# Meta keys as 16 rows at the end of the band, and head-by-head accumulation: a change to a two-layer hybrid encoder on one core

## What was changed

The change has five parts. (1) In group A the band stands first and the meta keys are 16 columns at its end. The logits have 400, 272 or 144 columns and not 512, 384 or 256; the zeroing of PSUM is gone; the meta block is transposed from 16 columns into 16 rows; ACT copies it out with a second instruction; and its product with the values has K = 16 and stands last. (2) In group B the ninth product has K = 16. (3) In group C the loop over heads is outside and the loop over direction inside. (4) Units of the meta tile are copied with 16 rows. (5) `GE_SLOTS` is 4.

```diff
-GE_SLOTS = 3
+GE_SLOTS = 4
...
-BAND_W = 512 + 384 + 256
+BAND_W = 400 + 272 + 144
...
@@ group C, output of a tile
-                first = True
-                for d, slot in enumerate((QF_, QB_)):
-                    if t == (MT, REAL - 1)[d]:
-                        continue
-                    for hh in range(2):
-                        hs = slice(hh * HD, (hh + 1) * HD)
+                for hh in range(2):
+                    hs = slice(hh * HD, (hh + 1) * HD)
+                    first = True
+                    for d, slot in enumerate((QF_, QB_)):
+                        if t == (MT, REAL - 1)[d]:
+                            continue
                         nc.tensor.matmul(psum[0:m, b + hh, 0:HD], qk[hs, slot, cols(t)], state[hs, d, t, :],
                                          start=first, stop=False)
-                    first = False
-                for hh in range(2):
+                        first = False
                     s_ap = pc_meta[:, hh, :] if t == MT else pc[:, t, hh, :]
-                    last = nc.tensor.matmul(psum[0:m, b + hh, 0:HD], s_ap, vg_c[0:m, t, hh * HD:(hh + 1) * HD],
-                                            start=False, stop=True)
+                    last = nc.tensor.matmul(psum[0:m, b + hh, 0:HD], s_ap, vg_c[0:m, t, hs], start=False, stop=True)
...
@@ group A on PE: scores, p_transposes, values
-                for at, ks in ((0, cols(MT)), (P, slice(f * P, (f + n) * P))):
+                for at, ks in ((0, slice(f * P, (f + n) * P)), (n * P, cols(MT))):
...
-                for j in range(n + 1):
-                    last = nc.tensor.transpose(psum[:, b, j * P:j * P + m], s_a[0:m, t % 2, h, j * P:(j + 1) * P],
-                                               ident[0:m, 0:m])
+                for j in range(n):
+                    nc.tensor.transpose(psum[:, b, j * P:j * P + m], s_a[0:m, t % 2, h, j * P:(j + 1) * P],
+                                        ident[0:m, 0:m])
+                last = nc.tensor.transpose(psum[0:META, b, n * P:n * P + m],
+                                           s_a[0:m, t % 2, h, n * P:n * P + META], ident[0:m, 0:m])
...
                 for j in range(n + 1):
-
-                    last = nc.tensor.matmul(psum[0:m, bank(o_key), h * HD:(h + 1) * HD], pT_a[:, h % 2, j, 0:m],
-                                            v_a[:, f + j - 1 if j else MT, v0:v0 + HD], start=j == 0, stop=j == n)
+                    kr = P if j < n else META
+                    last = nc.tensor.matmul(psum[0:m, bank(o_key), h * HD:(h + 1) * HD],
+                                            pT_a[0:kr, h % 2, j, 0:m],
+                                            v_a[0:kr, f + j if j < n else MT, v0:v0 + HD], start=j == 0, stop=j == n)
...
@@ group B on PE: values
-
-                    last = nc.tensor.matmul(psum[0:m, b, 0:P], aT_b[:, k, 0:m], vg_b[:, head_no(g), k, 0:P],
+                    kr = rows(k)
+                    last = nc.tensor.matmul(psum[0:m, b, 0:P], aT_b[0:kr, k, 0:m], vg_b[0:kr, head_no(g), k, 0:P],
...
@@ ACT: gate_in (vg_of and ge_of are cut to rows(t) too), exps, evac_probs
-                nc.scalar.copy(vg_of(u), psum[:, b, 0:2 * P])
+                nc.scalar.copy(vg_of(u), psum[0:m, b, 0:2 * P])
...
-                w = (window(t)[1] + 1) * P
+                w = window(t)[1] * P + META
...
-                nc.scalar.copy(pT_a[:, h % 2, 0:n + 1, 0:m], src[:, 0:n + 1, 0:m]).then_inc(released[bank(key)], 1)
+                nc.scalar.copy(pT_a[:, h % 2, 0:n, 0:m], src[:, 0:n, 0:m])
+                nc.scalar.copy(pT_a[0:META, h % 2, n, 0:m], src[0:META, n, 0:m]).then_inc(released[bank(key)], 1)
...
@@ DVE, group A (mask has the same new w)
-            for t in (TILES - 2, TILES - 1):
-                wait_read(dve, ("kT", l, g, t))
-            for b in range(2, 6):
-                ins = nc.vector.memset(psum[:, b, META:P], 0.0)
-            then(ins)
```

More of the change, by code:

```diff
@@ L375, in shape_constants @@
     zero = np.zeros((P, P), np.float32)
-    of_meta = np.where(j < META, 0, NEG).astype(np.float32) + zero
+    zm = np.zeros((P, META), np.float32)
     meta_q = np.where(j <= P - META + i, 0, NEG).astype(np.float32)
-    band = np.concatenate([of_meta, prev, zero, nxt, of_meta, zero, nxt, of_meta, meta_q], axis=1)
+    band = np.concatenate([prev, zero, nxt, zm, prev, zero, zm, meta_q, zm], axis=1)
     return {"eye": np.eye(P, dtype=np.float32), "rope_cos": np.concatenate([cos, cos], axis=2),
             "rope_sin": np.concatenate([-sin, sin], axis=2), "pair_mask": pair, "band_mask": band}
-BAND_W = 512 + 384 + 256
+BAND_W = 400 + 272 + 144
 CONSTS = shape_constants()
@@ L389, in band_columns @@
     if t == MT:
[L390 to L393, removed]
+        return slice(672, 816)
+    if t == REAL - 1:
+        return slice(400, 672)
+    return slice(P, 400) if t == 0 else slice(0, 400)
 def build(nc, x, meta, emb_ln_g, emb_ln_b, w_in, w_out, a_sink, b_lam, c_lb_logits, norm_cols,
@@ L482, in build @@
     k_a = sb(sa, "k_a", [P, 4, TOK], F32R)
-    s_a = sb(sa, "s_a", [P, 2, 4, 512])
+    s_a = sb(sa, "s_a", [P, 2, 4, 400])
     pT_a = sb(sa, "pT_a", [P, 2, 4, P])
@@ L597, in vg_of @@
         _, g, _, t = u
-        return vg_c[:, t, :] if g[0] == "C" else vg_b[:, head_no(g), t, :]
+        m = rows(t)
+        return vg_c[0:m, t, :] if g[0] == "C" else vg_b[0:m, head_no(g), t, :]
     def ge_of(u):
@@ L602, in ge_of @@
             return ge_a[:, u[3] % 2, :]
-        return ge[:, (VG[u] - 1) % GE_SLOTS, :]
+        return ge[0:rows(u[3]), (VG[u] - 1) % GE_SLOTS, :]
     def piece_of(u):
@@ L1152, in gate_in @@
             if name == "vg":
+                m = rows(x)
                 if VG[u] > GE_SLOTS:
@@ L1155, in gate_in @@
                 wait_filled(act, key)
-                nc.scalar.copy(vg_of(u), psum[:, b, 0:2 * P])
-                nc.scalar.activation(ge_of(u), psum[:, b, P:2 * P], ACT.Exp, scale=-1.0).then_inc(released[b], 1)
+                nc.scalar.copy(vg_of(u), psum[0:m, b, 0:2 * P])
+                nc.scalar.activation(ge_of(u), psum[0:m, b, P:2 * P], ACT.Exp, scale=-1.0).then_inc(released[b], 1)
             elif g == "A":
```

## What the kernel has to compute

```python
# group A: 4 query heads, 2 key heads, width 64; 128-query blocks
s_band = einsum('bnqhgd,bnkhd->bnhgqk', qb, k_band) * scale     # 3 neighbouring key blocks
s_meta = einsum('bnqhgd,bmhd->bnhgqm', qb, k_meta) * scale      # the 16 meta keys
s_band = where(ok, s_band, NEG)                                 # |t - s| <= 128
p = softmax(concatenate([sink_logit, s_meta, s_band], -1), -1)
out = p[meta] @ v_meta + p[band] @ v_band
# group B: 4 heads, each with two score maps of width 64 and values of width 128
a = softmax(q0 k0) - lam * softmax(q1 k1);  out = a @ v         # over all 1040 keys
# group C: 4 heads, per token t, forward and backward
S_t = diag(f_t) S_{t-1} + k_t v_t^T;  o_t = S_t^T q_t
y = rms_norm(o_forward + o_backward) * silu(gate)
```

## The kernel as it stood

| | before |
|---|---|
| median of three runs | 2035.93 us (2033.69 to 2038.55) |
| the profiled execution's own time | 2035.93 us |
| its span, first to last instruction | 2034.6 us |
| busy: PE, PEld, DVE, ACT, POOL | 87%, 81%, 60%, 44%, 18% |
| mean granted clock of TensorE | 0.948 |

### Its profile

How to read it: one execution, slowest core, us unless ns; L and a number is a source line. 1 busy time by engine, 2 the same in 40 slices (tenths; PEclk the granted TensorE clock), 3 DMA queues, 4 the chain that set the end, 5 groups by cost and what they waited for, 6 DMA issues and landing times. The chain is left out here.

```text
span 2034.6 us, 37112 instructions
## 1 busy us (share of the span) xinstructions
PE 1766.6 (87%) x14474; PEld 1645.5 (81%) x14474; DVE 1229.3 (60%) x2793; ACT 885.6 (44%) x2700; POOL 357.2 (18%) x122
## 2 busy tenths in 40 slices
PE   3898999999879897968988989999998798987796
PEld 3888888899778786857988888889988687876696
DVE  7584683455457777874176746834554566767615
ACT  5334434245325564663053344352552254645603
POOL 5410211210120101010343102112102101101024
PEclk9899999999889999989999999999998899998998
DMA  6200100100100000032121001001001000002222
GB/s 240 62 22 11 53 22 26 49 25 12 51 21 7 27 9 26 14 126 91 42 100 58 22 12 53 22 28 47 27 13 46 22 9 27 29 6 101 79 87 83
DMA packets 97132, 91.85 MB, mean 45 GB/s; under 512 B 5120, under 2 KB 87280, under 8 KB 96960
## 3 DMA queue, kind: packets, MB, share of 16 engines
q1 hardware_dynamic: 96960, 89.49, 13.5%
HBM read 68.30 MB, written 21.17 MB: 44 GB/s over the span
## 5 line engine op out<-in xcount | busy, mean ns | idle before, releaser
L771 PE MATMUL psum<-w_hi,hT_hi 128*128 128x256 f32 x2400 | 710.6, 296 | 31.4 <-DVE rb L1661 15.0
L771 PE MATMUL psum<-w_hi,hT_lo 128*128 128x256 f32 x2400 | 688.4, 287 | 0.0
L771 PE MATMUL psum<-w_lo,hT_hi 128*128 128x256 f32 x2400 | 687.3, 286 | 0.0
L771 PEld LDWEIGHTS psum<-w_hi,hT_hi 128*128 128x128 f32 x2400 | 467.4, 195 | 42.5 <-issue 27.1
L771 PEld LDWEIGHTS psum<-w_hi,hT_lo 128*128 128x128 f32 x2400 | 467.1, 195 | 0.0
L771 PEld LDWEIGHTS psum<-w_lo,hT_hi 128*128 128x128 f32 x2400 | 466.3, 194 | 0.0
L739 POOL CAST w_hi<-w_raw 128x2048 fp32r<-128x2048 f32 (+1 forms) x42 | 81.5, 1942 | 1082.4 <-DMA w_raw<-in_w_in 1081.9
L1061 PE MATMUL psum<-vg_b,aT_b 128*128 128x128 f32 (+1 forms) x1224 | 159.4, 283 | 35.7 <-ACT aT_b L1361 35.7
L741 POOL TENSOR_TENSOR w_lo<-w_raw,w_hi 128x2048 fp32r<-128x2048 f32 (+1 forms) x42 | 189.1, 4503 | 3.4
L1800 DVE TENSOR_REDUCE row_max<-psum 128x1 f32<-128x1024 f32 x136 | 165.4, 1216 | 28.3 <-PE psum L912 28.2
L1061 PEld LDWEIGHTS psum<-vg_b,aT_b 128*128 128x128 f32 (+1 forms) x1224 | 146.0, 190 | 43.7 <-ACT aT_b L1361 41.0
(11 more groups left out here) (161 smaller groups left out, 2838.7 us busy)
## 6 DMA issues: line engine op xcount, KB each, us to landing
w_raw<-in_w_in SPq DMA_DIRECT2D x52, 512.0 KB, 4.9
h_dram<-hbuf SPq DMA_DIRECT2D x16, 512.0 KB, 2.6
w_raw<-in_w_out SPq DMA_DIRECT2D x8, 1024.0 KB, 5.1
hbuf<-h_dram SPq DMA_DIRECT2D x16, 512.0 KB, 5.8
qk_b<-y_dram SPq DMA_DIRECT2D x16, 512.0 KB, 3.3
y_dram<-y_stage SPq DMA_DIRECT2D x96, 64.0 KB, 1.6
w_raw<-in_w_in SPq DMA_DIRECT2D x6, 1024.0 KB, 5.4
hbuf<-in_x SPq DMA_DIRECT2D x8, 512.0 KB, 7.5
```

The lines of the kernel that those rows point to most:

```text
L771: last = nc.tensor.matmul(out_ap, lhs[a](k), rhs[b](k), start=k == 0 and a + b == 0, stop=k == KT - 1 and b == 1)
```

## Expected

PE was taken to bound C's outputs, A's middle and B's middle heads. C +23.8, A +17.9 and -3.7, B +13.0 us sum to +51 us, so 2036 us becomes 2087 us, range 2060 to 2102 us.

## On the chip

The edit cost 2.8% of the run time.

| | before | after |
|---|---|---|
| median of four runs each | 2034.81 us (2031.45 to 2038.55) | 2090.94 us (2083.58 to 2102.20) |
| ratio, with 95% interval | | 1.0281 (1.0248 to 1.0312) |
| span of the profiled execution | 2034.6 us | 2092.8 us |
| mean granted clock | 0.948 | 0.932 |

The account below looks back on a forecast made before the run.

Parts of the forecast that it names:

- What bounds the kernel: PE bounds C's outputs, A's middle and B's middle heads, at least 96% busy; B's last head 73%, waiting for ACT.
- A change of rows costs 0.15 us, 0.20 with 128 moving columns, and 16 rows are a kind of their own: On PE, each switch of active row count has this price, and 16 rows do not count as part of 128.
- rival in which 16 rows are free: In A and B, changes to 16 rows cost nothing, leaving C and the scores: 2056 us; chance 0.09.
- that in which loads are pulled ahead of a change: Early weight loads hide every change of rows; C pays only for lost pairs, 13.6 us: 2046 us; chance 0.03.
- C, 23.8 us: C's outputs: 28 tiles pay 0.74 us and six pay 0.52 us, +23.8 us in all.
- the clock's mean is taken as unchanged: Whole kernel: all prices at the 2.4 GHz level, with no cost added for a lower mean clock.
- the hundredth that the prediction named as a sign of being wrong: Whole kernel: the prediction is wrong if the granted clock moves by more than a hundredth.
- The rival of more than the sum: Full prices in A and B give 64 us, 2100 us; idle slivers could lower the clock on top; chance 0.07.
- The two prices within C: C's outputs: 0.11 us for each period in which two halves no longer run together, 0.15 us for each change of rows.
- A, 17.9 - 3.7 us: Group A: values with 16 rows add 17.9 us over 68 changes in and out; fewer bare score loads save 3.7.
- B, 13.0 us: Group B: 68 changes into 16 rows at 0.20 us plus 2.2 us out, last heads counted half: +13.0 us.
- DVE, ACT, slots, 16-row copies: 0: Shorter masks and exponents, a second copy, a fourth gate slot and 16-row copies together change nothing, 0 us.

Follow-up runs that it names:

- c_only: The kernel before with only group C's loops changed, heads outside and directions inside; 2070.15 us, ratio 1.0206.
- a_only: The kernel before with only group A changed: meta keys as 16 columns at the end, their value product with K = 16 last; 2048.89 us, ratio 1.0088.
- c_pairs4: The kernel before with C's head pairs kept and head 0's scores moved between the two directions, four changes of rows a tile; 2049.94 us, ratio 1.0101.
- a_padded: The kernel before with group A's narrow logits, but meta probabilities in a zero-padded tile, so the value product keeps K = 128; 2023.27 us, ratio 0.9961.
- c_serial2: The kernel before with C's states issued head by head and both heads' scores behind them, two changes of rows a tile; 2034.80 us, ratio 1.0023.
- b_only: The kernel before with only group B's ninth value product changed to K = 16; 2042.66 us, ratio 1.0064.

## Afterwards

### Why the prediction came near, and where it was wrong

*What bounds the kernel.* Confirmed for C and A: c_only adds about 42 us to the kernel and 39.5 to C's outputs, a_only about 18 to the kernel and 18.9 to A. It was too wide for B: the earlier trace rows sampled 39 us of full steps, and the steps without a projection, already there in the trace of before, have 13% of idle PE.

*A change of rows costs 0.15 us, 0.20 with 128 moving columns, and 16 rows are a kind of their own.* Borne out: 0.147 in c_pairs4, 0.18 in B, and a_only against a_padded, 1.12 us in a tile. The rival in which 16 rows are free falls with the last, and that in which loads are pulled ahead of a change falls with c_pairs4.

*C, 23.8 us.* The step that failed is "the clock's mean is taken as unchanged": the mean went from 0.948 to 0.932, more than the hundredth that the prediction named as a sign of being wrong. The price at full clock was 21.1 us in the four stretches (22.7 with all 34 tiles: 28 x 0.72, four tiles 7 at 0.49, two tiles 8 at 0.31, where 0.52 was said for the six), and the stretches grew by 37.8. The 16.7 us between go with some 38 us more at the 1.2 GHz level, which c_only shows without the other parts. The rival of more than the sum named idle slivers and the clock, but with no price. That the slivers as such make the clock fall is argued, not shown: in C's stretches the half level took 7 us in c_serial2 (two changes of rows a tile), 10 before (two), 20 in c_pairs4 (four) and 48 with the change (four, and the pairs lost). It rises with the pauses, but c_pairs4 has as many of them as the change and less than half of its fall, so their number alone is not the cause, and what is stays open.

*The two prices within C.* The size was right and one mechanism was not. I charged 0.11 us for each period in which the heads are not issued together. c_serial2 issues them apart and pays nothing. The halves part only when a product with 128 rows stands between them. The prediction would have been 12 us too high for c_serial2 (28 x 0.44).

*A, 17.9 - 3.7 us.* Scores: 0.10 to 0.11 a call, as said. Values: out 0.14 and not 0.10, and in the rest of 0.28, 0.14, near the 0.15 said, so an inner tile pays 0.90 us where the terms give 0.83. Yet the stage grew by 10.2 us and not by 14.2. By the starts of head 0's values eleven steps grew by 0.83 to 0.92 us, 9.8 in all; the last three of each layer together changed by -0.07 and +0.55 us. From the first scores of a layer to its first values it is 0.67 us less, so counted from the scores A grew by 8.9 us. I had counted all 17 tiles as inner ones; that DVE and ACT set the edges is the likely reason, and no run tests it.

*B, 13.0 us.* This term was mis-sized. It counted all 51 tiles of the middle heads at 0.20; 29 have a projection behind them and pay 0.16 to 0.23, some 5.4 us. The last heads' undisturbed steps stay 8.52 us, where I had put half of 5.6. Measured 7.1 us, so 1.7 us are left for the clock and for scatter. The fall of the clock in B, 27 us more at half, thus cost little; that much of it lies where PE waits is likely and not tested. The ratio of b_only, about 13 us, would fit my 13.0; its trace does not bear that out, with 8.3 us in B.

*DVE, ACT, slots, 16-row copies: 0.* Masks and exponents are as forecast or a bit shorter, and the copies are two, in answer to the earlier trace rows:

```profile
L1715 DVE CUSTOM_DVE_ANT_0 s_a<-psum,band_sb 128x400 f32<-128x400 f32 x48 | 27.5, 573 | 5.3 <-PE psum L910 4.2
L1282 ACT ACTIVATE s_a<-s_a,neg_max 128x400 f32<-128x400 f32 x48 | 30.1, 628 | 28.4 <-DVE neg_max L1721 28.1
L1299 ACT COPY pT_a<-psum 128x384 f32<-128x384 f32 x48 | 22.9, 476 | 29.3 <-PE psum L952 29.3
L1300 ACT COPY pT_a<-psum 16x128 f32<-16x128 f32 x64 | 16.0, 249 | 0.0
```

The 0.73 us of both copies were forecast as 0.74. They are paid under PE's work, as a_padded shows, which has them too and is faster than before.

So 51 came near 56 by errors that offset each other, which is luck: between the two traces, 58.2 us apart, A and B were 9.9 us too high and C 14.0 too low in its stretches, with 3.1 us elsewhere, 1.7 of them C's last tiles. Four runs of the kernel after lie between 7 us below and 11 us above their median; that the parts alone sum to 42 + 18 + 13 = 73 us and the whole is 57 by its ratio may be in part such scatter of the clock, as in a_only, and I cannot divide it further.

### What to carry to other kernels

Count changes of active rows on TensorE as instructions of their own, read their price from starts of weight loads, and multiply it only by the steps in which PE is the bound. A small K among products with K = 128 is no saving: pad it with zeros that are written once. Where an order of work makes short products alternate between row counts, look at the granted clock of that stretch in a run, since here its falls cost about three quarters as much again as the pauses did at full clock.

### What the runs showed of the hardware that I had not expected

- Loads of one row half that are issued behind four of the other half still run beside them: 0.60 us for eight in c_serial2, 0.59 when issued in pairs.
- Leaving 16 rows for a load of 128 shows 0.14 us of itself even where that next load was covered before (0.25 from load to load, against 0.11).
- With PE shown as busy throughout, the clock stood at half for 48 of 139 us in C's outputs after the change and for 10 of 101 before. The same tile took 5.75 us at full clock and 8.80 us at 0.61.
- The same instructions of group A took 227.8 us in one kernel and 236.5 us in another, whose only differences lie in other stages.
